# Four buffers of attention weights, block splits moved, and the last store cut in six

### What does this kernel compute?

```python
def rglru_mixer(u, gate_in, conv_w, conv_b, wa, ba, wx, bx, lam):
    ...
    _, h = lax.associative_scan(combine, (a, b), axis=1)
    return h.astype(u.dtype) * jax.nn.gelu(gate_in)      # the recurrence's product

def nsa_mixer(q, k_c, v_c, k_s, v_s, k_w, v_w, gates, ...):
    def compress(t, pe, w1, w2):
        blk = t[:, cmp_idx] + pe[:, None, :]
        blk = blk.transpose(0, 1, 3, 2, 4).reshape(B, n_cmp, G, CMP_LEN * dk)
        return jax.nn.gelu(blk @ w1) @ w2
    kc = compress(k_c, pe_k, w1_k, w2_k)                 # key blocks
    vc = compress(v_c, pe_v, w1_v, w2_v)                 # value blocks
    # 16 heads: softmax(q k^T * scale + bias) @ v, once over kc/vc,
    # once over the selected blocks, once over the window; a gate for each
    ...

def first_block(x, p, ...):
    ...
        y = jnp.concatenate([rms_norm(y_lru, gnorm_lru[i]), rms_norm(y_nsa, gnorm_nsa[i])], axis=-1)
        h = h + rms_norm(y @ w_out[i], norm_mix_post[i])
```

### What was edited?

The two halves of four buffers of `s_att` are allocated apart, and each pair of heads has its own half. DVE now waits, before head n, for the transposes of head n - 4. The results of the last but one pair are multiplied after the transposes of head 15. ACT and DVE split the key blocks before the recurrence's product (`z`), and the value blocks behind the last quarter of the key's weights; the transposes of the gates move behind the first quarter of the key product; ACT takes the last quarter of the value's weights ahead of the first hidden activation. The last store goes out in six pieces of 4, 4, 4, 2, 1 and 1 tiles.

```diff
-    s_att = at("s_att", A + 40, [P, 2, 2, 384])
+    s_first, s_more = at("s_first", A + 40, [P, 2, 2, 384]), at("s_more", A + 88, [P, 2, 2, 384])
+
+    def s_att(hh):
+        return (s_first, s_more)[hh // 2 % 2][:, hh % 2, :, :]
...
-        for k in range(0, DT, 4):
-            sp_eng.wait_ge(res_added, ADDS[adds[-1]] - DT + k + 4)
...
+        pieces = ((0, 4), (4, 8), (8, 12), (12, 14), (14, 15), (15, 16))
+        for k, end in pieces:
+            sp_eng.wait_ge(res_added, ADDS[adds[-1]] - DT + end)
+            sp_eng.dma_start(out.rearrange("(k p) t -> p k t", p=P)[:, k:end, :], res[:, k:end, :]).then_inc(sem("stored"), 16)
...
@@ ACT
+            def block_high(kv):
+                s.wait_ge(sem("lru_vec"), 12 + kv)
+                s.wait_ge(sem("blk_pe"), kv + 1)
+                a(blk_s[:, kv, :, 0:60], blk[:, kv, :, :], ACT.Copy).then_inc(sem("blk_hi"), 1)
+            block_high(0)
             s.wait_ge(sem("in1_z"), 37)
             a(z[0:48, 36, :], z[0:48, 36, :], ACT.Sigmoid).then_inc(sem("gate_sig"), 1)
-
-            s.wait_ge(sem("lru_vec"), 13)
-            for kv in range(2):
-                s.wait_ge(sem("blk_pe"), kv + 1)
-                a(blk_s[:, kv, :, 0:60], blk[:, kv, :, :], ACT.Copy).then_inc(sem("blk_hi"), 1)
...
                 a(v_tok[:, tb, :, :], m[2 + tb][:, :].rearrange("p (a f) -> p a f", a=2), ACT.Copy).then_inc(sem("tok_cp"), 1)
+            block_high(1)
...
+            hi(c0 + 1, 3)
             hidden(0)
-            hi(c0 + 1, 3)
             hidden(1)
...
-                if it >= 4 and it % 2 == 0:
+                if it >= 4 and it % 2 == 0 and it < NH:
                     att_result(it // 2 - 2)
                 if it:
                     att_copy(it - 1)
+                if it == NH:
+                    att_result(NH // 2 - 2)
@@ DVE
-                if u == 36:
-                    v.wait_ge(sem("lru_act"), 4)
-                    v.wait_ge(vec, 12)
-                    e.tensor_tensor(z[:, 0:LT, :], lru_i[:, :, :], z[:, LT:2 * LT, :], ALU.mult).then_inc(vec, 1)
...
-            for kv in range(2):
+            def block_low(kv):
                 v.wait_ge(sem("blk_hi"), kv + 1)
...
+            block_low(0)
+            v.wait_ge(sem("lru_act"), 4)
+            v.wait_ge(sem("lru_vec"), 12)
+            e.tensor_tensor(z[:, 0:LT, :], lru_i[:, :, :], z[:, LT:2 * LT, :], ALU.mult).then_inc(sem("lru_vec"), 1)
             c0 = PH["cmp"][0]
             lo(c0, 3)
-            for q in range(4):
+            block_low(1)
+            lo(c0 + 1, 0)
+            for q in range(1, 4):
                 lo(c0 + 1, q)
...
-                    if it >= 2:
-                        v.wait_ge(sem("pt_mm"), 2 * it - 2)
+                    if it >= 4:
+                        v.wait_ge(sem("pt_mm"), 2 * it - 6)
@@ PE
                     last.then_inc(halves_used, 1)
+                    if kv == 0 and q == 0:
+                        turn_gates()
...
-                if it >= 3 and it % 2:
+                if it == NH:
+                    pair_results(NH // 2 - 2)
+                elif it >= 3 and it % 2 and it != NH - 1:
                     pair_results(it // 2 - 1)
```

More of the change, by code:

```diff
@@ L406, in _ @@
                 load(i, q)
-        for k in range(0, DT, 4):
-            sp_eng.wait_ge(res_added, ADDS[adds[-1]] - DT + k + 4)
-            sp_eng.dma_start(out.rearrange("(k p) t -> p k t", p=P)[:, k:k + 4, :], res[:, k:k + 4, :]).then_inc(sem("stored"), 16)
-        sp_eng.wait_ge(sem("stored"), 64)
+        pieces = ((0, 4), (4, 8), (8, 12), (12, 14), (14, 15), (15, 16))
+        for k, end in pieces:
+            sp_eng.wait_ge(res_added, ADDS[adds[-1]] - DT + end)
+            sp_eng.dma_start(out.rearrange("(k p) t -> p k t", p=P)[:, k:end, :], res[:, k:end, :]).then_inc(sem("stored"), 16)
+        sp_eng.wait_ge(sem("stored"), 16 * len(pieces))
     @block.scalar
@@ L612, in att_exp @@
                         n = 8 * b + 2 * qb + at_
-                        last = a(s_att[:, b, at_, c], s_att[:, b, at_, c], ACT.Exp, bias=stat[:, 64 + n:65 + n],
+                        last = a(s_att(hh)[:, at_, c], s_att(hh)[:, at_, c], ACT.Exp, bias=stat[:, 64 + n:65 + n],
                                  accum_out=stat[:, 96 + n:97 + n])
@@ L1252, in _ @@
                 if it < NH:
-                    if it >= 2:
-                        v.wait_ge(sem("pt_mm"), 2 * it - 2)
+                    if it >= 4:
+                        v.wait_ge(sem("pt_mm"), 2 * it - 6)
                     for at_ in range(2):
                         v.wait_ge(sem("s_mm"), 4 * (it // 2) + 2 * at_ + b + 1)
-                        e.scalar_tensor_tensor(s_att[:, b, at_, :], score_bank[b][at_][:, 0:384], HD ** -0.5, bias[:, it, :], ALU.mult, ALU.add).then_inc(sem("s_bias"), 1)
+                        e.scalar_tensor_tensor(s_att(it)[:, at_, :], score_bank[b][at_][:, 0:384], HD ** -0.5, bias[:, it, :], ALU.mult, ALU.add).then_inc(sem("s_bias"), 1)
                 if it:
@@ L1262, in _ @@
                     v.wait_ge(sem("s_bias"), 2 * it + 2)
-                    e.tensor_reduce(stat[:, 80 + 8 * b:82 + 8 * b], s_att[:, b, :, 0:128], AX.X, ALU.max).then_inc(sem("att_top"), 1)
-                    e.tensor_reduce(stat[:, 82 + 8 * b:84 + 8 * b], s_att[:, b, :, 128:384], AX.X, ALU.max).then_inc(sem("att_top"), 1)
+                    e.tensor_reduce(stat[:, 80 + 8 * b:82 + 8 * b], s_att(it)[:, :, 0:128], AX.X, ALU.max).then_inc(sem("att_top"), 1)
+                    e.tensor_reduce(stat[:, 82 + 8 * b:84 + 8 * b], s_att(it)[:, :, 128:384], AX.X, ALU.max).then_inc(sem("att_top"), 1)
                 if it:
@@ L1280, in _ @@
                         f = stat[:, 128 + 8 * o + 2 * qb:130 + 8 * o + 2 * qb]
-                        e.tensor_tensor(s_att[:, o, :, c], s_att[:, o, :, c],
+                        e.tensor_tensor(s_att(it - 1)[:, :, c], s_att(it - 1)[:, :, c],
                                         f.unsqueeze(2).to_broadcast([P, 2, c.stop - c.start]), ALU.mult).then_inc(sem("att_p"), 1)
@@ L2030, in _, with turn_gates @@
             last.then_inc(sem("tok_mm"), 1)
[L2031 to L2034, removed]
+            def turn_gates():
+                pe.wait_ge(sem("gate_sig"), 1)
+                for tb in range(2):
+                    last = nc.tensor.transpose(m[4][:, 48 * tb:48 * tb + 48], z[0:48, 36, 128 * tb:128 * tb + 128], ident[0:48, 0:48])
+                last.then_inc(sem("tok_mm"), 1)
             for kv in range(2):
@@ L2113, in transposes @@
                     for n in range(3):
-                        last = nc.tensor.transpose(m[2 + at_][:, 128 * n:128 * n + 128], s_att[:, hh % 2, at_, 128 * n:128 * n + 128], ident[:, :])
+                        last = nc.tensor.transpose(m[2 + at_][:, 128 * n:128 * n + 128], s_att(hh)[:, at_, 128 * n:128 * n + 128], ident[:, :])
                     last.then_inc(sem("pt_mm"), 1)
```

### Where does the old version spend its time?

One profiled execution on the slowest core, in us unless ns is written; L12 is line 12 of the kernel. 1 busy time (PEld: TensorE's weight loads), 2 busy tenths in 40 slices (PEclk: granted clock), 3 DMA queues, 4 the chain that ended last, 5 costly groups with the idle time before them and its releaser, 6 DMA issues.

```text
span 3636.4 us, 63323 instructions
## 1 busy us (share of the span) xinstructions
PE 3459.7 (95%) x21770; PEld 3026.5 (83%) x21770; DVE 2325.8 (64%) x3755; ACT 1840.3 (51%) x2784; POOL 510.8 (14%) x546
## 2 busy tenths in 40 slices
PE   9997999999999999999999999999579999999998
PEld 7885888888888888878888888888468788888887
DVE  5687665555555766775665565778975665565566
ACT  4466454545454654544554454554554554444443
POOL 0000400111114100214000001134012000000105
PEclk9998999999999999999999999998589999999999
DMA  6561545555555555434455555553035465555555
GB/s 212 168 187 46 179 142 195 184 190 183 193 185 191 168 190 172 160 129 156 146 189 191 187 188 189 195 192 102 25 107 188 139 193 191 185 190 188 185 187 188
DMA packets 176004, 615.99 MB, mean 169 GB/s; under 512 B 18998, under 2 KB 28280, under 8 KB 175624
## 3 DMA queue, kind: packets, MB, share of 16 engines
q1 hardware_dynamic: 173180, 609.35, 51.4%
q10 hardware_dynamic: 2700, 4.96, 0.5%
HBM read 611.35 MB, written 2.88 MB: 169 GB/s over the span
## 4 chain that ended last, share of the span: by engine, by line
PE 88%; DVE 9%; ACT 1%; issue 1%; DMA 0%; POOL 0%; ACTq 0%; DVEq 0%; SPq 0%; POOLq 0%
PE bank L1873 53%; PE bank L1876 27%; PE m L1896 2%; DVE prod L1656 1%; DVE w_lo L1006 1%; DVE st L1659 1%; DVE st L1661 1%; PE m L1898 1%; PE m L1886 1%; ACT w_hi L428 0%; DVE y L1033 0%; PE m L2114 0%; DVE s_att L1257 0%; PE m L2384 0%; PE m L2285 0%
## 5 line engine op out<-in xcount | busy, mean ns | idle before, releaser
L1006 DVE TENSOR_TENSOR w_lo<-w_raw,w_hi 128x1024 fp32r<-128x1024 f32 x1086 | 1335.9, 1251 | 819.8 <-ACT w_hi L428 813.7
L1873 PE MATMUL bank<-act,w_hi 128*128 128x512 f32 x6016 | 1514.4, 394 | 8.6 <-DVE w_lo L1006 7.9
L428 ACT ACTIVATE w_hi<-w_raw 128x1024 fp32r<-128x1024 f32 x1090 | 1130.1, 1055 | 394.0 <-PE bank L1876 351.4
L1873 PEld LDWEIGHTS bank<-act,w_hi 128*128 128x128 f32 x6016 | 1084.2, 189 | 207.9 <-DVE w_lo L1006 8.9
L1876 PEld LDWEIGHTS bank<-act,w_lo 128*128 128x128 f32 x6016 | 822.2, 191 | 58.9
L1876 PE MATMUL bank<-act,w_lo 128*128 128x256 f32 x6016 | 840.2, 283 | 0.0
L1873 PE MATMUL bank<-ffn,w_hi 128*128 128x512 f32 x2432 | 613.5, 393 | 1.2 <-DVE w_lo L1010 1.0
L437 ACT ACTIVATE low<-bank 128x256 f32<-128x256 f32 x542 | 207.8, 383 | 782.1 <-PE bank L1876 781.2
L1873 PEld LDWEIGHTS bank<-ffn,w_hi 128*128 128x128 f32 x2432 | 436.7, 189 | 78.7 <-DVE w_lo L1010 1.2
L1014 DVE TENSOR_TENSOR ev<-bank,low 128x256 f32<-128x256 f32 x468 | 198.2, 424 | 249.4 <-ACT low L437 243.5
L1876 PEld LDWEIGHTS bank<-ffn,w_lo 128*128 128x128 f32 x2432 | 334.0, 190 | 25.1
(11 more groups left out here) (403 smaller groups left out, 2492.3 us busy)
## 6 DMA issues: line engine op xcount, KB each, us to landing
w_raw<-stream SPq DMA_DIRECT2D x1148, 512.0 KB, 3.4
bias<-toeplitz SPq DMA_DIRECT2D x4, 512.0 KB, 8.9
out<-res SPq DMA_DIRECT2D x4, 512.0 KB, 2.9
res<-x_t SPq DMA_DIRECT2D x2, 512.0 KB, 9.1
res<-x_t ACTq DMA_DIRECT2D x2, 512.0 KB, 11.4
bias<-toeplitz SPq DMA_DIRECT2D x4, 256.0 KB, 12.1
b_raw<-s_b ACTq DMA_DIRECT2D x1, 1024.0 KB, 6.6
c_raw<-s_c ACTq DMA_DIRECT2D x1, 1024.0 KB, 4.8
```

What stands on the lines that cost most here:

```text
L428: a(w_hi[:, q, :], w_raw[:, q, :], ACT.Copy).then_inc(hi_ready, 1)
L1006: e.tensor_tensor(w_lo[:, q, :], w_raw[:, q, :], w_hi[:, q, :].bitcast(F32), ALU.subtract).then_inc(lo_ready, 1)
L1873: mm(bank[w][:, 0:2 * n], w_hi[:, q, wt], x(h * hk + k, 0, 2 * n), start=(h == 0 and k == 0), stop=False)
```

### What were the times without the change?

| what | before |
|---|---|
| time, median of 3 | 3639.76 us (3639.36 to 3640.39) |
| the profiled execution: its time, its span | 3638.22 us, 3636.4 us |
| busy in the span: PE, DVE, ACT | 95%, 64%, 51% |
| 240.00 to 252.70 us (end of `in1`, block split): PE, DVE busy | 6.86, 12.63 us of 12.70 |
| 252.70 to 266.60 us (compression): PE, DVE busy | 12.83, 7.10 us of 13.90 |
| 305.00 to 349.00 us (heads): PE, DVE, ACT busy | 30.62, 35.16, 34.04 us of 44.00 |
| 349.00 to 357.20 us (last results of the heads): PE busy, granted clock | 8.20 us of 8.20, 0.67 |
| transfer of 512 KB of `out`, issue to landing | 2.9 us |

### What happened to the run time?

The kernel needs nearly the same time, 0.32% less.

The changed kernel takes 3629.14 us (median of 8 executions, 3625.77 to 3631.38) against 3639.56 us before (8 executions beside them, 3638.31 to 3640.39). The ratio is 0.9968, with a 95% interval of 0.996 to 0.9977: 10.4 us faster. The profiled execution took 3630.26 us with a span of 3628.5 us.

The account below looks back on a forecast made before the run. Outside 115 us of mixer and the last 3 us, the prediction took the rest of the 3636 us as bound by PE. Blocks 1.2 + heads 4.5 - last results 1.0 + store 0.8 = 5.5 us gave 3634.3 us, range 3629.5 to 3638.5.

Parts of the forecast that it names:

- DVE waits 12.6 us for the transposes: Heads: four buffers can remove at most the 12.6 us that DVE spends in 13 waits for the transposes.
- only 4.5 us of it would come out: Heads: seven pairs, with part of the gain lost where PE's clock is low, give 4.5 us.
- The prices by pair: Heads: a pair shrinks by 1.09 us while ACT also splits output projection weights, later pairs by 1.5 us.
- The discount: Heads: part of the seven pairs' gain is lost where PE's clock is low, about half, leaving 4.5 us.
- ScalarE is next in line: Heads: ACT limits next, entering one exponential with no gap and the following with 1.09 us.
- the new order of the last results: End of heads: PE waits for head 15 and the last pair for the single result bank, costing 1.0 us.
- the way to 3643 us: Output projection: PE, busier among the heads, draws a low clock; with the new waits 3643 us; chance of slower 0.06.
- the key blocks start 2.1 us earlier: Blocks: PE starts the key product about 2.1 us earlier, but the first head awaits the bias; 1.2 us gained.
- the last store in small pieces: Store at the kernel's end: a last piece of a quarter of the bytes should save 0.8 us.

### Why the prediction missed

The main cause of the 10.4 us (3639.56 us before, 3629.14 us after) is that vector work on a head no longer waits until TensorE has transposed the head two before it. With the four buffers, the stretch of the 16 heads fell from 72.75 to 61.52 us. With the old wait put back into the changed kernel the stretch took 72.55 us and the whole kernel 3641.75 us, no faster than before; with the four buffers alone in the old kernel the stretch took 61.47 us and the kernel 3625.36 us, against 3640.24 us before it.

The prediction was 3634.3 us, in a range of 3629.5 to 3638.5 us; 3629.14 us lies just below it. Step by step:

- That DVE waits 12.6 us for the transposes, that this is the ceiling, and that the buffers set it free: right. 11.23 of the 12.6 us came out.
- That only 4.5 us of it would come out: this term failed, and it is the step that put the prediction out of its range. The prediction took 1.09 us off each early pair of heads and 1.5 us off each later one, from the gaps in ScalarE's timeline, which for seven pairs would be near 9 us, and then took off about half for TensorE's low clock. The prices by pair came out somewhat low: the first pair shrank by 3.45 us, a pair in the middle by 1.11 us, the last three by 1.72 to 1.97 us. The discount was the larger error. The pairs in which TensorE's clock was low had the longest waits before (1.74 and 1.63 us for heads 2 and 3, 1.45 and 1.44 us for heads 6 and 10, against 0.57 us for the heads beside those two; the mean granted clock was 0.60 to 0.71 there and 1.00 beside them), and the buffers took most of that away as well. With three of six transposes done twice per head the heads took 61.18 us, no longer than without. What the low clock still cost can be bounded in the changed kernel's trace: from 291.62 to 298.39 us the chain of waits runs over TensorE, in a stretch with a mean granted clock of 0.74, and leads on, over ScalarE, to a wait of VectorE of 0.82 us, where the kernel with doubled transposes has 0.19 us. As an estimate from these two rows, the low clock cost under 1 us, where the discount had taken off more than 4 us.
- That ScalarE is next in line: wrong in the main. VectorE has the most work among the heads, 57.33 of the 61.52 us after the change (58.14 of 72.75 us before), against 51.83 us of ScalarE, and in five of seven pairs the gain was VectorE's own waits to within 0.2 us. An added copy of 0.4 us per head on ScalarE cost 0.4 us in all in the kernel before, and in the changed one 2.9 us of 6.4 us by the medians and 1.98 us in the stretch of the heads. So ScalarE's work shows only where VectorE must wait for it. In the last heads both are nearly full, in a ring of 3.21 us per head: ScalarE's exponentials of one head, then VectorE's reciprocal of their sum and its maxima of the next head, then the next exponentials. That VectorE's own work sets most of the pace was not tested by a run; the traces show it.
- That the new order of the last results (those of the last but one pair of heads multiplied behind the transposes of the last head) costs 1.0 us through its waits: the waits were foreseen, the clock was not. In the traces the end of the heads grew by 3.94 us, from 6.90 to 10.84 us, and with the old order put back into the changed kernel it took 5.89 us and the kernel 3624.02 us, 5.1 us less. Of the 4.95 us between these two traces, 1.69 us are TensorE's idle time and 3.26 us are slower work. In the changed kernel TensorE idled for 1.90 us, worked 1.19 us, idled 1.25 us, and then ran at 0.50, its level of 1.2 GHz, until the output projection. With the old order the clock fell as well, to a mean of 0.65, but came back to a mean of 0.93 within this work, which had no gap. The three traced kernels with the new order and no added TensorE work took 10.83 to 10.84 us for this stretch; the one with the doubled transposes took 6.95 us, with the same two waits. The Trainium skill, in "TensorE: Matmul & The Clock Gate", section "What's actually happening", says that a gate lets through half or all of the clock's pulses according to how busy the array has been. The traces agree, with 0.50 in this stretch of the changed kernel and 1.00 in the same stretch of the one with more transposes.
- That TensorE, busier among the heads, might draw a low clock behind them, the way to 3643 us: a low clock did come there, but after idle time. With more work on TensorE the stretch ran at 1.00.
- That the key blocks start 2.1 us earlier but bring only 1.2 us, since the bias holds the first head back: right. The way from the end of the input projection to the compressed scores is 1.41 us shorter, and DVE's wait for the bias grew from 9.6 to 12.25 us. In the four other kernels with the new order of blocks this way is 1.1 to 1.8 us shorter than before.
- That the last store in small pieces gives 0.8 us: right, 0.88 us.

The two misses partly cancel: 6.7 us more from the heads, 2.9 us less at their end, which is luck and not accuracy. The terms as the traces have them add up to 9.6 us (1.41 + 11.23 - 3.94 + 0.88). The spans of the two profiled executions are 7.9 us apart and the medians 10.4 us; executions of the changed kernel differ by up to 5.6 us. Outside the mixer and the store the two traces differ by some 1 to 2 us, which no run explains. The same holds for the buffers alone: 11.2 us in the traces' spans and 14.9 us between the medians.

### What carries over to other kernels?

Where an engine of a software pipeline waits on every item for a buffer, count that wait as the gain, pair by pair, and take off only what it will then wait for another engine. The engine with the most work in the stretch, here VectorE, is the first candidate for the next limit. An engine that itself idles for that work should not be charged with its low clock unless the chain of waits runs over it. After the buffers, look for the ring of engines that remains, and for what stands in an in-order queue ahead of the next link. Fill TensorE's last waits of a pipelined phase with work that is ready: here 1.69 us of idle time came with 3.26 us of slower work.

### What did the runs show of the hardware?

More work on TensorE did not make the kernel slower, and by the medians made it faster. 48 added transposes, whose results nothing needs, raised the mean granted clock of the heads from 0.86 to 0.92 and that of their end from 0.50 to 1.00; the end took 6.95 us instead of 10.84 us, and the medians are 3625.57 and 3629.14 us, with ranges that overlap. The clock did not follow from one gap alone: both kernels idled for 1.25 us ahead of the last transposes, and the granted clock behind it was 0.50 in one and 1.00 in the other. Nor was a fallen clock lost for the rest of a stretch: with the old order of the last results it fell to a mean of 0.65 and came back to a mean of 0.93 while TensorE worked on without a gap. The last pieces of the store, 128 KB each, landed 1.8 us after their issue, where 512 KB took 2.9 us: a quarter of the bytes took 62% of the time.
